# Forty-eight conditioning chunks moved into the second block, three panel places there, and a rotary exchange by SBUF transfers

### Which function is being tuned?

```python
# first block, two layers, 256 latent and 256 context tokens, d = 2048
for l in range(2):
    shift, scale, gate = split(silu(c) @ w_ada[l] + b_ada[l], 3)      # the same with c_ctx for the context
    h = rms_norm(x, norm_g[l]) * (1 + scale) + shift
    q, k, v, g_gqa, cq, ckv, kr, g_mla = split(h @ w_in[l])
    q, k = rms_norm(q, q_gain), rms_norm(k, k_gain)                   # 8 heads of q, 2 of k, 128 wide
    q, k = apply_rope(q), apply_rope(k)                               # latent tokens: [x1 cos - x2 sin, x2 cos + x1 sin]
    ...                                                               # low-rank q, k, v of the second attention; its rope
    x = x + gate * (concat(attend(q, k, v) * silu(g_gqa), attend_mla(...) * silu(g_mla)) @ w_out[l])
x = rms_norm(x, final_g)
# second block, one layer, with its own conditioning vector c_2
sh1, sc1, ga1, sh2, sc2, ga2 = split(silu(c_2) @ w_ada_2 + b_ada_2, 6)
h = rms_norm(x, g_mix) * (1 + sc1) + sh1
x = x + ga1 * mixer(h)                  # forgetting attention and a gated recurrence, one output projection
h = rms_norm(x, g_ffn) * (1 + sc2) + sh2
x = x + ga2 * peer(h)                   # 8 heads pick 16 of 16384 experts for each token
return rms_norm(x, g_final)
```

### What was edited?

The first block keeps 112 chunks; the other 48 are done in the second block, 26 in its input projections, 10 in its output projection and 12 in its query projection. Both chunk buffers and the vector of `c_2` stay in use for that, and the second block's panels have three places (two ring places and the second vector's place) instead of six. The first block's chunks are spread anew. In the second layer of the first block the eight queries and two keys have their halves exchanged by two transfers from SBUF to SBUF each, issued by ScalarE, one step earlier relative to the rotation than the matmul was. The load of `c_2` moves behind the first layer, its activation into the second layer's input projection, and the store of the last gate behind the keys of the expert stage.

```diff
+ADA_WITH_LAT = ADA0[2] - 2 * DC
+ADA_FIRST = N_ADA - 2 * DC - 3 * DC
...
+        SECOND = (0, 1, 5)
...
-        slot_of = [None] * COND + [i % SLOTS if i < first_2 else (i - first_2 + SLOTS) % len(ring_at) for i in range(COND, first_u)]
+        slot_of = [None] * COND + [i % SLOTS if i < first_2 else SECOND[(i - first_2) % len(SECOND)] for i in range(COND, first_u)]
...
-                    gr["rope_at"] = swap_at + 1
+                    gr["rope_at"] = swap_at + (2 if gr.get("moved") else 1)
...
-        spread(COND, 46, [0] * 5 + [1.1] * 12 + [1.4] * 18 + [0] * 2)
-        spread(COND + 37, 14, [1] * 6 + [0])
-        spread(COND + 44, 32, [1] * 14 + [0] * 2)
-        for j, n in enumerate([2] * 5 + [1] * 12 + [2] * 4 + [1] * 16):
+        spread(COND, 42, [0] * 5 + [1.2] * 12 + [1.35] * 18 + [0] * 2)
+        spread(COND + 37, 3, [0] * 3 + [1] * 3 + [0])
+        spread(COND + 44, 19, [1] * 14 + [0] * 2)
+        for j, n in enumerate([0] * 3 + [1] * 25 + [0] + [1] * 7 + [0]):
             ada_after[COND + 60 + j] = n
-        spread(COND + 97, 9, [1] * 6 + [0])
-        spread(COND + 104, N_ADA - 2 * DC - 147, [1] * 13 + [0] * 3)
+        spread(COND + 97, 4, [0] * 3 + [1] * 3 + [0])
+        spread(COND + 104, ADA_FIRST - 100, [1] * 13 + [0] * 3)
+        for j, n in enumerate([0] + [1, 1, 0, 1] * 2 + [0, 1, 0, 1] + [0, 1, 0] + [1, 1, 0] * 6 + [1] * 5 + [0] * 3):
+            ada_after[first_2 + j] = n
+        spread(first_2 + 42, 10, [1] * 14 + [0] * 2)
+        spread(first_2 + 58, 12, [0] + [1] * 12 + [0] * 3)
...
-            of_q = [dict(x=[q[:, i, sl]], w=HD, gain=[("q_gain", layer)], rope=q[:, i, S:T2], pair=0) for i in range(8)]
+            of_q = [dict(x=[q[:, i, sl]], w=HD, gain=[("q_gain", layer)], rope=q[:, i, S:T2], pair=0, moved=layer == 1) for i in range(8)]
...
-                        sp.wait_ge(ada_used, N_ADA - 2 * DC)
+                        sp.wait_ge(ada_used, ADA_WITH_LAT)
...
-                    ahead = len(ring_at) if max(gs, default=0) + 1 >= first_2 else SLOTS
+                    ahead = len(SECOND) if max(gs, default=0) + 1 >= first_2 else SLOTS
...
-                if gr.get("swap_at") == step:
+                if gr.get("swap_at") == step and not gr.get("moved"):
...
+        exchanged = [fm[:, :], region(AR + 8704, RC, T2)[:, RC - 1, 0:S]]
...
+                if gr.get("swap_at") == step and gr.get("moved"):
+                    act.wait_ge(normed, gr["ms"] + 1)
+                    if gr["moves"] >= 2:
+                        act.wait_ge(roped, moved_before[gr["moves"]])
+                    for a, b in ((0, HD // 2), (HD // 2, 0)):
+                        act.dma_start(exchanged[gr["moves"] % 2][a:a + HD // 2, :],
+                                      gr["rope"][b:b + HD // 2, :]).then_inc(exchange_in[gr["moves"] % 2], 16)
...
-                chain(dve.tensor_tensor_reduce(junk[:, :], w, cact[:, v_, :], 1.0, 0.0, ALU.mult, ALU.add,
+                chain(dve.tensor_tensor_reduce(junk[:, :] if n < ADA_FIRST else w, w, cact[:, v_, :], 1.0, 0.0, ALU.mult, ALU.add,
...
-                    x, t = gr["rope"], bank(SWAP_BANK)[:, 0:S]
+                    x, t = gr["rope"], exchanged[gr["moves"] % 2] if gr.get("moved") else bank(SWAP_BANK)[:, 0:S]
...
-                    dve.wait_ge(swapped, gr["sw"] + 1)
+                    if gr.get("moved"):
+                        dve.wait_ge(exchange_in[gr["moves"] % 2], 32 * (gr["moves"] // 2 + 1))
+                    else:
+                        dve.wait_ge(swapped, gr["moves"] + 1)
```

More of the change, by code:

```diff
@@ L268, in build @@
         roped = sem("roped")
+        exchange_in = [sem(f"exchange_in{i}") for i in range(2)]
         s_ready = sem("s_ready")
@@ L313, in build @@
         stages = []
-        totals = dict(out=0, V=0, A=0, N=0, sq=0, ms=0, swap=0, unit=0, head=0, xn=0, ada=0, xh=0, xl=0, md=0, half=0, gate=0)
+        totals = dict(out=0, V=0, A=0, N=0, sq=0, ms=0, swap=0, turned=0, moved=0, unit=0, head=0, xn=0, ada=0, xh=0, xl=0, md=0, half=0, gate=0)
         split_out = []
@@ L412, in inside @@
                 if "rope" in gr:
+                    gr["before"] = totals["swap"] if layer == 0 else 0
                     gr["swap_at"] = swap_at = max(ready_at, swap_at) + 1
-                    gr["rope_at"] = swap_at + 1
+                    gr["rope_at"] = swap_at + (2 if gr.get("moved") else 1)
                     totals["swap"] += 1
+                    gr["moves"] = totals["moved" if gr.get("moved") else "turned"]
+                    totals["moved" if gr.get("moved") else "turned"] += 1
         def add(st, made):
@@ L495, in build @@
                 begun["next"], st["quad"], st["ahead"] = st, QUAD, 2 * QUAD
+            if layer == 1:
+                st["post"] = "c2"
             g += 37
@@ L498, in build @@
             sl = slice(lo, T2)
-            of_q = [dict(x=[q[:, i, sl]], w=HD, gain=[("q_gain", layer)], rope=q[:, i, S:T2], pair=0) for i in range(8)]
-            of_k = [dict(x=[k[:, i, :]], w=HD, gain=[("k_gain", layer)], rope=k[:, i, S:T2], pair=0) for i in range(2)]
+            of_q = [dict(x=[q[:, i, sl]], w=HD, gain=[("q_gain", layer)], rope=q[:, i, S:T2], pair=0, moved=layer == 1) for i in range(8)]
+            of_k = [dict(x=[k[:, i, :]], w=HD, gain=[("k_gain", layer)], rope=k[:, i, S:T2], pair=0, moved=layer == 1) for i in range(2)]
             of_kr = [dict(x=[], stat=False, rope=kr[:, S:T2], pair=1)]
@@ L553, in build @@
             st["sides"] = kr
-            st["ropes"] = [dict(rope=qr[:, i, S:T2], pair=1, sw=totals["swap"] + i, of=st["outs"][i]) for i in range(4)]
+            st["ropes"] = [dict(rope=qr[:, i, S:T2], pair=1, sw=totals["swap"] + i, moves=totals["turned"] + i, of=st["outs"][i])
+                           for i in range(4)]
             totals["swap"] += 4
+            totals["turned"] += 4
             g += 7
@@ L558, in build @@
                 stage("load_g", x=G2[i], chunks=(8 + 4 * i, 12 + 4 * i), engines=("sp",))
-            if layer == 0:
-                stage("load_c2", engines=("sp",))
             def mla_kq(h, q=q, kn=kn, qr=qr, kr=kr):
@@ L581, in build @@
             summed = gemm(g, DC, out_proj)
-            if layer == 0:
-                summed["post"] = "c2"
             first = summed["outs"][0]["half"]
@@ L591, in build @@
                     o["gained"] = ("final_g", out_chunk(o["n"] - summed["outs"][0]["n"]))
-            stage("store_x", x=X, gate=layer == DEPTH - 1, engines=("sp",))
+            stage("store_x", x=X, engines=("sp",))
+            if layer == 0:
+                stage("load_c2", engines=("sp",))
         X = X[:, :, S:T2]
@@ L690, in build @@
         keys["choose"], keys["upto"] = 0, queries["k"]
+        stage("store_gate", engines=("sp",))
         g += 1
@@ L870, in _ @@
                     nout += 1
[L871 to L875, removed]
+                elif st["kind"] == "store_gate":
+                    sp.wait_ge(ada_used, N_ADA - 2 * DC)
+                    a = ADA0[2] + 5 * DC
+                    with nc.allow_non_contiguous_dma(reason="one column of the gates becomes a row"):
+                        sp.dma_start(gate2_d.rearrange("o (c p) -> p (o c)", p=P),
+                                     mod[:, a:a + DC, LAT:LAT + 1].rearrange("p a b -> p (a b)")).then_inc(gate2_out, 16)
                 elif st["kind"] == "load_gain":
@@ L1140, in pe_inside @@
                     pe.matmul(bank(SUM_BANK)[:, 0:w], ones[:, :], sq[:, n % 2, 0:w], start=True, stop=True).then_inc(sq_used, 1)
-                if gr.get("swap_at") == step:
-                    if gr["sw"]:
-                        pe.wait_ge(roped, gr["sw"])
+                if gr.get("swap_at") == step and not gr.get("moved"):
+                    if gr["before"]:
+                        pe.wait_ge(roped, gr["before"])
                     if gr.get("stat", True):
@@ L1569, in build @@
         fm = sb("fm", [P, S])
+        exchanged = [fm[:, :], region(AR + 8704, RC, T2)[:, RC - 1, 0:S]]
+        moved_before = {}
+        for gr in (gr for s_ in stages for gr in s_.get("inside", ()) if gr.get("moved")):
+            moved_before[gr["moves"] + 2] = gr["sw"] + 1
         def raw_panel(g):
@@ L1664, in taken @@
                     act.preload_act_table_set("natural_log_exp_and_others")
-                if st.get("post") == "c2" and p_ == 1:
+                if st.get("post") == "c2" and p_ == 2:
                     act.wait_ge(c2_in, 16)
@@ L2571, in taken @@
                     dve_gated(dve, p_ - LY0 - 1)
+                for j in range(o["ada"]):
+                    ada_chunk(dve, o["ada0"] + j, chain)
                 if p_ == LY0 + 6:
```

### What does the profiler show before the change?

How to read it: one execution, slowest core, us unless ns; L and a number is a source line. 1 busy time by engine, 2 the same in 40 slices (tenths; PEclk the granted TensorE clock), 3 DMA queues, 4 the chain that set the end, 5 groups by cost and what they waited for, 6 DMA issues and landing times.

```text
span 3214.9 us, 39706 instructions
## 1 busy us (share of the span) xinstructions
PE 2915.2 (91%) x15118; PEld 2329.1 (72%) x15118; DVE 2459.4 (77%) x3409; ACT 1230.5 (38%) x1885; POOL 714.9 (22%) x744
## 2 busy tenths in 40 slices
PE   7999999899999998999999999999999996756663
PEld 3677787777879997798999999888888885222221
DVE  2489996757878887588644655898989996988886
ACT  3332224444244345445535454444444442111111
POOL 0001100001310100051000000222222225777773
PEclk9999999999999999999999999999999998888877
DMA  9655673536859794377444544999999999999997
GB/s 392 262 209 195 253 287 128 197 118 249 314 217 339 285 369 170 150 283 268 155 148 145 184 171 159 415 413 416 403 417 405 414 396 367 390 409 409 409 410 311
DMA packets 164173, 934.87 MB, mean 291 GB/s; under 512 B 23824, under 2 KB 44560, under 8 KB 56720
## 3 DMA queue, kind: packets, MB, share of 16 engines
q0 software_dynamic: 75264, 503.46, 39.9%
q1 hardware_dynamic: 74896, 405.80, 32.4%
q10 hardware_dynamic: 13824, 23.07, 1.9%
HBM read 902.89 MB, written 29.37 MB: 290 GB/s over the span
## 4 chain that ended last, share of the span: by engine, by line
PE 65%; DVE 16%; DMA 8%; issue 4%; POOL 4%; ACT 2%; DVEq 0%; ACTq 0%; POOLq 0%; SPq 0%
PE psum L1310 32%; PE psum L1209 17%; DMA memh<-dots,memr 4%; DVE psum L2690 3%; DVE w_lo L1632 3%; PE psum L1507 3%; DVE junk L2166 2%; PE psum L1526 2%; PE psum L1260 2%; POOL memr L1077 2%; POOL memh L1065 1%; PE psum L1274 1%; DMA memr<-in_peer_v_dram,memr 1%; PE psum L1241 1%; PE psum L1448 1%
## 5 line engine op out<-in xcount | busy, mean ns | idle before, releaser
L1632 DVE TENSOR_TENSOR w_lo<-memr,w_hi 128x1024 fp32r<-128x1024 f32 x642 | 782.0, 1242 | 309.6 <-ACT w_hi L1625 309.0
L1625 ACT ACTIVATE w_hi<-memr 128x1024 fp32r<-128x1024 f32 x642 | 671.8, 1057 | 869.6 <-PE psum L1310 331.1
L1310 PE MATMUL psum<-h_hi,w_hi 128*128 128x512 f32 (+1 forms) x1600 | 558.0, 349 | 7.7 <-DVE w_lo L1632 7.2
L1310 PE MATMUL psum<-h_hi,w_lo 128*128 128x512 f32 (+1 forms) x1600 | 547.9, 342 | 0.0
L1310 PE MATMUL psum<-h_lo,w_hi 128*128 128x512 f32 (+1 forms) x1600 | 547.8, 342 | 0.0
L2166 DVE CUSTOM_DVE_ANT_0 junk<-memr 128x2048 bf16<-128x2048 f32 x208 | 486.9, 2341 | 38.0 <-DMA memr<-in_ada_dram 36.0
L1209 PE MATMUL psum<-w_hi,l_hi 128*128 128x512 f32 x1024 | 399.1, 390 | 3.9 <-DVE w_lo L1632 3.1
L1209 PE MATMUL psum<-w_hi,l_lo 128*128 128x512 f32 x1024 | 398.4, 389 | 0.0
L1209 PE MATMUL psum<-w_lo,l_hi 128*128 128x512 f32 x1024 | 398.4, 389 | 0.0
L1553 PE MATMUL psum<-memr,memh 128*128 128x512 f32 x448 | 246.0, 708 | 147.0 <-ACT memh L2085 118.3
L1044 POOL DMA_DIRECT2D memr<-in_ada_dram x160 | 86.6, 542 | 1188.8 <-DVE mod L2169 1060.6
(11 more groups left out here) (335 smaller groups left out, 4684.2 us busy)
## 6 DMA issues: line engine op xcount, KB each, us to landing
memr<-in_panels_dram SPq DMA_DIRECT2D x341, 1024.0 KB, 7.5
memr<-in_ada_dram POOLq DMA_DIRECT2D x160, 1024.0 KB, 5.2
dots<-sq ACTq DMA_DIRECT2D x64, 256.0 KB, 9.8
memh<-in_panels_dram SPq DMA_DIRECT2D x10, 1024.0 KB, 13.5
memr<-in_xin_dram SPq DMA_DIRECT2D x4, 1024.0 KB, 8.6
memr<-in_panels_dram SPq DMA_DIRECT2D x8, 512.0 KB, 16.1
gstore<-sq ACTq DMA_DIRECT2D x16, 256.0 KB, 2.8
memh<-gstore SPq DMA_DIRECT2D x2, 2048.0 KB, 8.0
```

Of the source, the lines that this page charges most:

```text
L1310: ins = pe.matmul(bank(o["bank"])[:, 0:o["w"]], w_[:, c, :], x_[:, kc, :], start=kc == 0 and j == 0, stop=kc == DC - 1 and j == 2)
L1625: act.activation(hi, a, ACT.Copy).then_inc(hi_ready, 1)
L1632: dve.tensor_tensor(lo_, a, hi.bitcast(F32), ALU.subtract).then_inc(lo_ready, 1)
```

### How long did it take before?

| | before |
|---|---|
| time, median of 3 runs | 3216.02 us (3206.22 to 3217.96) |
| time of the profiled execution | 3216.67 us |
| span of the profile | 3214.9 us |
| TensorE (PE) busy | 2915.2 us, 91% |
| VectorE (DVE) busy | 2459.4 us, 77% |
| ScalarE (ACT) busy | 1230.5 us, 38% |
| GpSimd (POOL) busy | 714.9 us, 22% |
| chunk products, L2166 | 208 of 2341 ns on average (the first 48 chunks have two) |
| HBM read | 902.89 MB |
| chain that ended last | PE 65%, DVE 16%, DMA 8%, issue 4% |

### Faster or slower?

About level: a run takes 0.21% more time than it did.

The changed kernel takes 3222.51 us, against 3214.40 us for the kernel before, run beside it (20 runs each). The ratio is 1.0021, with a 95% interval of 1.0014 to 1.0028. Two disturbed executions of the change (4836.74 and 10090.32 us) are left out of the ratio; the others lie between 3214.35 and 3227.96 us. The traced execution took 3215.93 us, which is in the lower part of that spread, so the two traces are about equally long (spans of 3214.9 and 3213.3 us) while the medians are 8 us apart.

The account below looks back on a forecast made before the run. TensorE was taken to bound the kernel up to about 2020 us, DMA and the row sums the expert stage after it. 3216 less 17 removed plus 5 added gave about 3204 us, range 3190 to 3219.

Parts of the forecast that it names:

- the price of the added chunks: Second block's input projections: VectorE has room, 39.31 us busy of 63 around the recurrence; two chunks charged, 5 us.
- The output and query projections: Second block's output and query projections: they leave room on VectorE for one chunk per panel.
- Three places instead of six: Second block's panels: three places instead of six still leave about 18 us to refill one.
- The gain in the first block: First block, 48 chunks gone: about 6 us of up-projection waits and 4 us of split-weight waits come back.
- The exchange of halves: Layer 1's eight queries and two keys: ten times 0.43 us and one 2.1 us wait removed, 4 to 6 us.
- The seam: Seam into the second block: panels no longer wait for the last chunk, worth perhaps 2 us.
- The named way to slower: Query panels: ten exchanges each some 4 us late, TensorE waits for split weights, near 3240 us; slower by over 0.5%: 0.10.

Follow-up runs that it names:

- second trace: The changed kernel run once more, as it is, beside the kernel before on the same chip: 3225.79 us, ratio 1.0020; its traced execution took 3213.34 us.

### Why was the prediction wrong?

The prediction was 3204 us, from 17 us gained in the first block and at the seam into the second, less 5 us charged for the chunks that move. Measured were 3222.51 us against 3214.40 before, ratio 1.0021 (1.0014 to 1.0028).

The main cause: the chunk products were put on VectorE exactly where VectorE had no room. In the second block's input projections they cost 22.8 us and took back most of the 26.4 us that the first block had gained. In the traces that stretch (from the end of the paired first two panels to the output projection's long run) takes 292.1 us before and 318.9 after (316.4 in a second trace). With the 48 products alone left out, and their loads and the three places kept, it takes 296.1 us. The whole kernel then takes 3192.98 us, ratio 0.9921 (0.9902 to 0.9941), about 30 us less than with the products. What they cost beyond the stretch is shown by the times, but no trace shows where.

Point by point:

- **The step that failed: the price of the added chunks.** The prediction said that VectorE has room in the second block's input projections, read this from one part of them (39.31 us busy of 63, around the recurrence), and charged two products, 5 us. Measured, the products cost 22.8 us in this stretch and about 30 us in the whole time. The part before the recurrence, the panels of its input (lx), was not looked at. There VectorE was busy 39.04 of 47.6 us already, with two weight splits of 1.22 us a panel (L1632, 22.8 us in all) and the convolution (L2456, 11.6 us, its main part). Its room was 47.6 - 39.0 = 8.6 us. Six products came there, each 2.29 us and with its readout and bias 2.6 us: 15.5 us. The part grew from 47.6 to 59.9 us. VectorE's rows there before and after (line, engine, operation, names, count, busy us, mean ns, idle before); the first fence is of the kernel before, the second, with the added products, of the changed kernel:

```profile
L1632 DVE TENSOR_TENSOR w_lo<-memr,w_hi 128x1024 fp32r<-128x1024 f32 x19 | 22.8, 1222 | 8.3 <-ACT w_hi L1625 8.3
...
L2456 DVE SCALAR_TENSOR_TENSOR memr<-memr,cols 128x256 f32<-128x256 f32 x24 | 11.6, 485 | 0.9
```

```profile
L2191 DVE CUSTOM_DVE_ANT_0 memr<-memr 128x2048 f32<-128x2048 f32 x6 | 13.7, 2286 | 0.0
```

- **In the stretch, where the products stand counts for more than how many there are.** With only the first nine of its 26 products left out, the stretch fell from 318.9 to 302.1 us, 16.8 of the 22.8 us that leaving out all gave back (14.3 us against the second trace of the change; nine 26ths of 22.8 would be 8). The 17 products later in the stretch cost 302.1 - 296.1 = 6.0 us. The output and query projections, with 22 more, became 1.7 us longer, as the prediction had it: there VectorE did have room (busy 106 us of 191 before, 158 of 192 after). The whole time doesn't show the same shares: without the nine the kernel took 3213.10 us, ratio 0.9982 (0.9968 to 0.9996), 12.7 us less than the 3225.79 us of the change on the same chip, while all 48 cost about 30. The traces put only some 7 us on the other 39 (6.0 in the stretch, 1.0 in the two projections behind it), and where the rest arises stays open.
- **The late VectorE carried further.** TensorE waited 8.6 us for the convolution before the recurrence's matmuls. With three places, a panel's load starts only when VectorE has split the panel that holds the place: one load was asked for at 1508.79 us and landed 6.58 us later, in the chain. Then TensorE's granted clock fell, and the recurrence's matmuls took 9.49 us instead of 7.17. (With all products left out they took 9.81 us, after a wait of 4.4 us, so this last part is not the products' alone.)
- **Three places instead of six: right that they do no harm by themselves.** In the kernel before, with only the places changed, the stretch took 292.1 us, as before, and the kernel 3219.08 us, ratio 1.0008 (0.9995 to 1.0022). Whether the products would cost less with six places was not run.
- **The chunk loads: not charged at all, a small part of the stretch, more of the whole time.** Without them, with products of the same size kept, the stretch took 314.9 us, 4.1 less (1.5 less than in the second trace), and the kernel 3213.42 us, ratio 0.9985 (0.9973 to 0.9997), 9 to 12 us below the change.
- **The gain in the first block: right in kind, too small.** The prediction counted only TensorE's listed waits: 10 us from the up-projections and the split weights. Of these the 8.6 us in the up-projections went away whole, and the waits for split weights in the first block fell from 7.2 to 3.7 us, close to what was forecast. But by the traces the stages from the first matmul to the second block's paired panels became 26.4 us shorter in sum, 8.4 and 9.8 us of it on the way to the two value up-projections, where chunks had stood in VectorE's path. The listed waits (4.2 and 4.4 us there) understate it, since they are only the gaps that the profile puts down to VectorE. Without this error, which is of the opposite sign, the forecast would have been lower still.
- **The exchange of halves: priced about right, and worth nothing in the end.** Put at 4 to 6 us, it saved 3.8 us in the second layer's input projection (188.5 us with matmuls, 184.6 with transfers), but by the end of the first block none of this was left (1339.85 and 1339.77 us from the first matmul). The kernel took 3221.32 us with the exchange back on TensorE and 3222.51 and 3225.79 us with transfers, ratios 1.0012 (0.9999 to 1.0024), 1.0021 and 1.0020: no gain that the times show. One row was misread in pricing it: the prediction took 5.39 us for VectorE's wait for a late chunk, but that is the load's own time in the chain, and VectorE stood idle only 1.5 us before that product. The sum did not use the figure.
- **The seam: no gain.** The prediction gave 2 us for panels that no longer wait for the last chunk. The way from the second value up-projection to the end of the paired panels became 2.4 us longer in this pair of traces; over all traces it is 195.6 and 198.0 us with all chunks in the first block, 196.8 to 199.2 us with 48 of them moved, so neither a gain nor a loss is clear.
- **The named way to slower did not happen.** It was late exchanges that stall VectorE. The transfers landed in 5.7 us (median), and no wait for them shows in the waits.

Left open: both traced executions of the change (3215.93 and 3213.34 us) lie below the medians of their runs, and the trace's sums end level with the kernel before. The 6 us or more by which a typical execution is longer lie in no trace here. The times say that they are gone when either the products or the loads are left out, not why. The runs with the products left out lie close together (3192.73 to 3196.82 us, four runs), but why the others spread was not found. One trace shows that executions can differ in the first block too: with nine products of the second block left out, the first block, whose code is unchanged, took 1345.7 us from the first matmul to the paired panels instead of 1339.8, and two chunk loads of the second layer stand in its chain with 11.9 and 11.6 us.

### What carries over to other kernels?

Work moved to an engine "with room" has to be set against that engine's load beside each panel where it will stand; an average, or the stage next to it, doesn't price it. Here VectorE was busy 82% of the panels of the recurrence's input, and nine operations of 2.6 us, six there and three in the part behind it, cost 16.8 us of the 22.8 us that all 26 cost in this stage. And a gain that a trace shows in one stage may not last: of the 3.8 us that the transfers saved in one input projection nothing was left at the end of the first block. What a step is worth is read at the end of the kernel, with that step alone put back.

### What did the runs show of the hardware?

A late producer can cost more than its wait: after the wait TensorE may start at a lower clock. The stretches after the 8.6 us wait in the changed kernel (stretch and length, PE busy, PE clock, DMA share, GB/s):

```profile
1523.00:1526.00 3.00, 0.00 (x0) 0.50 0.70 254
1526.00:1529.00 3.00, 2.74 (x7) 0.50 0.25 101
1529.00:1532.00 3.00, 3.00 (x11) 0.67 0.19 27
1532.00:1535.00 3.00, 3.00 (x16) 1.00 0.79 322
```

The granted clock fell to half (1.2 of 2.4 GHz) while TensorE stood idle and came back some microseconds after work began. The 32 matmuls of the recurrence took 9.49 us instead of 7.17, and two panels of 48 matmuls later in the stretch, which also followed waits, 7.24 and 7.44 us instead of 5.76: together 5.5 us of the 26.8 that the stretch lost. Not all of this is the products' doing: with all of them left out, the recurrence's matmuls took 9.81 us, after a wait of 4.4 us, and the later panels 5.76. The Trainium skill says in "TensorE: Matmul & The Clock Gate", Part 1 (The HAM clock gate), that the gate has two states, 1.2 and 2.4 GHz; the rows agree, with 0.50 and 1.00 and one mixed stretch (0.67) between them.
